# Hybrid attention and expert block on 8 cores: small loads moved to earlier stages with semaphores of their own, rotation tables ahead of the first norm, a third row-tile buffer, and the weight staging copies spread differently

**Profiler page.** One profiled execution on the slowest core, in us unless ns is written; L12 is line 12 of the kernel. 1 busy time (PEld: TensorE's weight loads), 2 busy tenths in 40 slices (PEclk: granted clock), 3 DMA queues, 4 the chain that ended last, 5 costly groups with the idle time before them and its releaser, 6 DMA issues.

```text
span 1140.0 us, 21320 instructions; the slowest of 8 cores (1098.8 to 1140.0 us)
## 1 busy us (share of the span) xinstructions
PE 754.8 (66%) x6718; PEld 457.1 (40%) x6770; DVE 434.9 (38%) x980; ACT 551.7 (48%) x919; POOL 377.5 (33%) x544
## 2 busy tenths in 40 slices
PE   0467765066887899999999946774075755675471
PEld 0244443022334555555555523333054643454341
DVE  1467775035630444544443403276411211121120
ACT  1477775035534898899877822343032312232130
POOL 1244455013312763333333100005642333333350
PEclk9999996568887998999988887886577878787885
DMA  9569865816522789999999668989659999999975
GB/s 156 126 119 149 139 119 93 116 27 105 100 37 41 114 109 111 116 113 158 111 123 125 82 179 252 326 266 149 77 146 245 248 247 262 252 247 251 266 137 104
DMA packets 58325, 175.05 MB, mean 154 GB/s; under 512 B 11413, under 2 KB 11925, under 8 KB 57685
## 3 DMA queue, kind: packets, MB, share of 16 engines
q0 software_dynamic: 27680, 90.89, 52.5%
q1 hardware_dynamic: 27081, 73.35, 23.5%
q10 hardware_dynamic: 3456, 9.44, 2.7%
HBM read 198.47 MB, written 85.71 MB: 249 GB/s over the span
## 4 chain that ended last, share of the span: by engine, by line
PE 36%; DMA 30%; issue 11%; DVE 10%; ACT 7%; POOL 3%; SPq 1%; DVEq 0%; ACTq 0%; POOLq 0%
PE pb L987 10%; DMA out<-yq,LQ 8%; DMA hs<-h_rows,LT 8%; PE pb L1003 5%; DMA X<-x 4%; ACT pbuf L1030 3%; DMA zb<-gk_b 3%; PE pb L1536 3%; DMA gcol<-g_col 3%; PE pb L698 2%; PE pb L1229 2%; DMA xt<-x 2%; POOL lists L1215 1%; DMA ent<-c_ent 1%; PE pb L678 1%
## 5 line engine op out<-in xcount | busy, mean ns | idle before, releaser
L1030 ACT ACTIVATE pbuf<-pb 128x1024 bf16<-128x1024 f32 x256 | 254.9, 1022 | 48.7 <-PE pb L987 41.2
L987 PE MATMUL pb<-qhT,khT 96*128 96x512 bf16 x512 | 165.7, 406 | 7.4 <-ACT pbuf L1030 4.2
L1003 PEld LDWEIGHTS pb<-vo,pbuf 128*128 128x128 bf16 x2048 | 102.9, 101 | 79.6 <-issue 27.1
L1585 ACT ACTIVATE xT<-pb 128x1024 bf16<-128x1024 bf16 x32 | 32.7, 1023 | 184.9 <-PE pb L1513 184.9
L1003 PE MATMUL pb<-vo,pbuf 128*128 128x65 bf16 x2048 | 111.0, 198 | 8.1 <-issue 7.5
L314 POOL DMA_DIRECT2D w_bf<-w_exp x96 | 51.8, 541 | 165.9 <-PE pb L987 113.0
L1453 POOL DMA_INDIRECT out<-yb,LT x32 | 50.9, 1590 | 159.6 <-DVE yb L1630 84.8
L1536 PE MATMUL pb<-xT,wsl 128*128 128x160 bf16 x1024 | 97.2, 258 | 0.0
L1536 PEld LDWEIGHTS pb<-xT,wsl 128*128 128x128 bf16 x1024 | 88.7, 111 | 10.9 <-issue 5.3
L1630 DVE TENSOR_SCALAR yb<-pb,LT 128x512 f32<-128x512 f32 x32 | 24.0, 751 | 141.0 <-PE pb L1547 141.0
L1229 PE MATMUL pb<-wo,hT 128*128 128x512 bf16 x248 | 65.5, 424 | 17.4 <-DVE X L1321 15.9
(11 more groups left out here) (270 smaller groups left out, 1497.2 us busy)
## 6 DMA issues: line engine op xcount, KB each, us to landing
w_bf<-w_exp POOLq DMA_DIRECT2D x96, 512.0 KB, 8.7
wsl<-w_bf SPq DMA_DIRECT2D x104, 384.0 KB, 20.9
wsl<-w_bf ACTq DMA_DIRECT2D x24, 384.0 KB, 16.3
xt<-x SPq DMA_DIRECT2D x16, 512.0 KB, 7.1
X<-x SPq DMA_DIRECT2D x16, 512.0 KB, 11.9
out<-X SPq DMA_DIRECT2D x16, 512.0 KB, 8.0
h_rows<-hb SPq DMA_DIRECT2D x16, 256.0 KB, 6.2
wo<-w_out POOLq DMA_DIRECT2D x1, 2048.0 KB
```

What stands on the lines that cost most here:

```text
L987: ins = e.matmul(PA[n % 2][:, kt * 512:(kt + 1) * 512], lhsT=khT[0:96, h, k * 128:(k + 1) * 128], rhs=qhT[0:96, h, qb * 512:(qb + 1) * 512 ...
L1003: ins = e.matmul(P[4 + par][:, q * 66:q * 66 + 65], lhsT=pbuf[m % 4][:, kt * 512 + q * 128:kt * 512 + (q + 1) * 128], rhs=vo[:, k, h, 0:65 ...
L1030: e.activation(out=pbuf[n % 4][:, :], in_=PA[n % 2][:, :], func=AF.Exp, scale=scale).then_inc(s("a_p"), 1)
L1585: e.activation(out=xT[:, i % 8, :, 0:MAIN], in_=Pb[tr_no(i) % 2][:, :].rearrange("p (c n) -> p c n", c=8), func=AF.Copy).then_inc(s("a_xT" ...
```

**Timings so far.**

- median of 3 runs: 1142.21 us (1135.25 to 1144.60)
- the profiled execution's own time: 1141.62 us
- its span on the slowest core (core 2): 1140.0 us
- projection, first instruction to the last key tile: about 0 to 197 us
- wait, then gate stage: 197 to 235 us, 235 to 353 us
- attention: 353 to 665 us
- output projection and routing: 665 to 826 us
- experts, with an extra tile of core 2 at its end: 826 to 1140 us

**Reference program.**

```
h = rms_norm(x, norm1_gain)
proj = h @ w_in                    # q,k,v,gate of GLA; low-rank decay; MLA q_down, kv_down, k_rope
A: bidirectional chunked gated linear attention (4 heads, chunks of 64), normed, times silu(gate)
B: latent attention: q and k from rms-normed low-rank parts, per-head norm, rotary on 32 of 96
   columns with cos/sin(positions * inv_freq), full softmax over 2048 keys, 8 heads
x = x + concat(A, B) @ w_out
h = rms_norm(x, norm2_gain)
group = top-1 of 4, experts = top-2 of 8 in that group; each expert is
   (silu(h @ w_gate) * (h @ w_up)) @ w_down, d_expert 256, times its routing weight
out = x + sum of the two experts
```

**Patch.**

1. The first loads have semaphores of their own: `d_id` for `ident`, `d_g1` for `g1`; `d_gm` now counts only `gm` and `gcol`, `d_pos` only positions and frequencies.
2. The row tiles rotate over three buffers `xt` instead of two.
3. On ACT, all sines stand ahead of `root(0)`; on DVE, both folds stand ahead of `scale_x(0)`.
4. POOL waits for `xt0` and `g1` before it issues `wv`, `wqb` and `wkvb`; `wqk` and `wlr` are issued at the second tile.
5. `waug` and `zb` are loaded by SP during the projection (semaphore `d_gate`). The list presets and the fill of `h2_rows` with zeros go behind the masks at the start of attention, and `sp_gate` is gone. `zb` moves to the end of the memory.
6. DVE waits for the masks at their first use instead of at the start of attention.
7. Of the 56 staging copies in attention, 8 go into the gate stage (behind every second tile of line 698), and the other 48 stand at every fifth step instead of every fourth.
8. `g2`, the router biases, `tri`, `rtc` and `ent` are loaded late in attention instead of behind the first weight loads of the output stage, and the router weights `wr` at step 200. Their buffers move ahead of the ring, and `g2`, which lay in memory that the attention still uses, moves with them. `NPRE` becomes 7 and `NRING` 9.

```
-        xt = [A("xt%d" % i, [128, D], F32) for i in range(2)]
+        xt = [A("xt%d" % i, [128, D], F32) for i in range(3)]
...
-        g2 = A("g2", [128, D], F32, at=L0)
...
-        A.reset(E1 + 16384 + 12288 * NEARLY)
+        A.reset(E1 + 16384)
+        g2 = A("g2", [128, D], F32)
...
+        W0 = A.mark()
+        A.reset(W0 + 12288 * NEARLY)
...
-            e.dma_start(out=ident[:, :], in_=ident_d[:, :]).then_inc(s("d_pos"), 16)
+            e.dma_start(out=ident[:, :], in_=ident_d[:, :]).then_inc(s("d_id"), 16)
...
-                if t >= 2:
-                    e.wait_ge(s("v_hb"), t - 1)
+                if t >= 3:
+                    e.wait_ge(s("v_hb"), t - 2)
...
+                if t == 3:
+                    e.dma_start(out=waug[96:128, :], in_=waug_d[:, :]).then_inc(s("d_gate"), 16)
+                    e.dma_start(out=zb[:, 0:4], in_=zb_d[:, :]).then_inc(s("d_gate"), 16)
...
                 if t == 0:
-                    e.wait_ge(s("d_gm"), 48)
+                    e.wait_ge(s("d_g1"), 16)
...
             e.dma_start(out=wm[:, :, :], in_=wm_d[:, :, :]).then_inc(s("d_wm"), 16)
+            e.wait_ge(s("d_xt0"), 16)
+            e.wait_ge(s("d_g1"), 16)
             e.dma_start(out=wv[:, :, :], in_=wv_d[:, :, :]).then_inc(s("d_wup"), 16)
...
+            for i in range(8):
+                e.wait_ge(s("p_g"), 2 * i + 1)
+                stage_w(e, 40 + i)
...
-            e.wait_ge(s("d_cout"), 48)
             for n in range(NST):
...
-                if n % 4 == 1 and n // 4 < 56:
+                if n % 5 == 1 and n // 5 < 48:
                     e.wait_ge(s("p_s"), n)
-                    stage_w(e, 40 + n // 4)
+                    stage_w(e, 48 + n // 5)
```

More of the change, by code:

```diff
@@ L241, in build @@
         hb2 = hbF.bitcast(BF16)
-        A.reset(E1 + 16384 + 12288 * NEARLY)
+        A.reset(E1 + 16384)
+        g2 = A("g2", [128, D], F32)
+        ent = A("ent", [128, NT, 2, 2], I32)
+        entg = ent.bitcast(F32)
+        wr = A("wr", [128, 8, 36], BF16)
+        rbias = A("rbias", [128, 36], F32)
+        tri = A("tri", [128, 128], BF16)
+        onesb = A("onesb", [128, 128], BF16)
+        rtc = A("rtc", [128, 128], F32)
+        W0 = A.mark()
+        assert W0 <= E1 + 24576
+        A.reset(W0 + 12288 * NEARLY)
         hsF = A("hs", [128, NHS, HW], F32)
@@ L279, in build @@
         hid = [A("hid%d" % b, [128, 2 * CAP], BF16) for b in range(2)]
-        ring_at = [E1 + 16384 + 12288 * k for k in range(NEARLY)]
+        ring_at = [W0 + 12288 * k for k in range(NEARLY)]
         assert ring_at[-1] + 12288 <= R0 - NT * 1024
@@ L604, in pool_proj @@
             e.memset(vo[:, :, :, 64:66], 1.0).then_inc(s("g_set"), 1)
-            e.dma_start(out=wqk[:, :, :], in_=wqk_d[:, :, :]).then_inc(s("d_wgla"), 16)
-            e.dma_start(out=wlr[:, :, :], in_=wlr_d[:, :, :]).then_inc(s("d_wgla"), 16)
-            e.wait_ge(s("d_gm"), 48)
+            e.wait_ge(s("d_gm"), 32)
             e.wait_ge(s("a_cs"), 4)
@@ L619, in pool_proj @@
                 i = t % 2
+                if t == 1:
+                    e.dma_start(out=wqk[:, :, :], in_=wqk_d[:, :, :]).then_inc(s("d_wgla"), 16)
+                    e.dma_start(out=wlr[:, :, :], in_=wlr_d[:, :, :]).then_inc(s("d_wgla"), 16)
                 for j in range(3 * t // 2, 3 * (t + 1) // 2):
@@ L1057, in dve_gla @@
                     e.wait_ge(s("p_og"), 2 * f)
+                else:
+                    e.wait_ge(s("d_cout"), 48)
                 e.tensor_tensor(out=Am[:, :, :], in0=P[6][:, :].rearrange("p (h n) -> p h n", h=4), in1=bcast_ap(mskf[:, :], [[0, 4], [1, 128]]),
@@ L1138, in pool_att @@
                     e.dma_start(out=wo[:, :, :], in_=wo_d[:, :, :]).then_inc(s("d_wo"), 16)
+                if n == 200:
+                    e.wait_ge(s("p_pv"), 192)
+                    e.dma_start(out=wr[:, :, 0:4], in_=wrg_d.ap().rearrange("(c p) n -> p c n", p=128)).then_inc(s("d_wo"), 16)
+                    e.dma_start(out=wr[:, :, 4:36], in_=wre_d.ap().rearrange("(c p) n -> p c n", p=128)).then_inc(s("d_wo"), 16)
                 pool_gla(e, n)
@@ L1150, in sp_att @@
                 e.dma_start(out=X[:, b, :], in_=x_d[b * 128:(b + 1) * 128, :]).then_inc(s(X1[b][0]), 16)
+            e.dma_start(out=g2[:, :], in_=bcast_row(g2_d, D)).then_inc(s("d_crt"), 16)
+            e.dma_start(out=rbias[:, 0:4], in_=bcast_row(brg_d, 4)).then_inc(s("d_crt"), 16)
+            e.dma_start(out=rbias[:, 4:36], in_=bcast_row(bre_d, 32)).then_inc(s("d_crt"), 16)
+            e.dma_start(out=tri[:, :], in_=tri_d[:, :]).then_inc(s("d_crt"), 16)
+            e.dma_start(out=rtc[:, :], in_=rtc_d[:, :]).then_inc(s("d_crt"), 16)
+            e.dma_start(out=ent[:, :, :, :], in_=ent_d.ap().rearrange("p (t k w) -> p t k w", t=NT, k=2)).then_inc(s("d_crt"), 16)
             e.wait_ge(s("p_pv"), 256)
@@ L1204, in pool_out @@
         def pool_out(e):
[L1205 to L1207 removed]
             e.memset(onesb[:, :], 1.0).then_inc(s("g_set"), 1)
[L1209 removed]
+            e.wait_ge(s("d_cgla"), 48)
             for q, (t0, n) in enumerate(GRP):
```

70 lines of the change are left out of this document (24 added, 46 removed).

**Effect.** Run time went down by 6.3%.

The changed kernel takes 1067.86 us in the median of 4 runs (1064.80 to 1070.89), the kernel before 1140.66 us beside it: ratio 0.9368, 95% interval 0.9336 to 0.9399. That is 72.8 us less where 64.5 were forecast, 1078 us with a range of 1062 to 1098. The profiled execution took 1068.01 us, its span is 1066.5 us on core 4; core 2, the slowest before, takes 1063.5.

The account below looks back on a forecast made before the run. The slowest core's chain of waits, many for small transfers, with DMA engines full in late stretches, was taken as the bound. Terms -12 - 1.6 - 37.7 - 3.7 - 15 + 5.5 = -64.5 took 1142.2 to 1078 us, range 1062 to 1098.

Parts of the forecast that it names:

- Start: Start of the projection: tables and first norm earlier, first `wv` matmul at 36 instead of 48.10 us; 12 us saved, 8 to 17.
- third buffer: Projection: a third row buffer removes ACT's one wait for a row tile; 1.6 us saved, 0 to 3.
- `gcol`: Start: by the skill's packet rule the tiny-row load crawls again, putting the first `wv` matmul at 37.5 instead of 36 us.
- Gap: Ahead of the gate stage: PE's idle time waiting for `zb` goes; 37.7 us saved, 37 to 38.
- Clock of the gate stage: Gate stage's first eight matmuls: nothing counted for PE's clock, 0 to 3 us; the skill's rule would give 3 us more.
- Staging copies: Copies in attention, moved and spaced wider: nothing gained, at most 5 us lost.
- Attention as a whole: Attention stage: only PE's wait at its start counted, 3.7 us saved, and nothing for the copies.
- The masks' part: Start of attention: PE's idle wait for `krt`, held back until the masks are there, goes; 3.7 us saved, 3 to 4.
- Output stage: Start of the output stage: DVE's 22.5 us wait for `ent` goes, but the first store stays behind weights; 15 us saved, 9 to 20.
- Two of its signs: Output stage: DVE's first addition to `X` within 3 us of attention's end, and PE no longer idle behind it.
- Ring slot: Expert stage: one ring slot fewer, so 23 experts' weights instead of 22 load there; 5.5 us lost, 4 to 7.
- The rival with 0.03: Attention: less rest and more transfers lower PE's granted clock to about 0.75 or below, kernel slower, 1145 us; chance 0.03.

Follow-up runs that it names:

- b_gate: The kernel before with only the gate loads moved into the projection, list presets and zero fill behind the masks: 1122.86 us, ratio 0.9677 to the kernel before.
- a_even: The changed kernel with its 8 extra gate-stage copies moved to that stage's first eight rounds, three copies per round: 1068.10 us, ratio 0.9383 to the kernel before.
- a_stage4: The changed kernel with staging copies placed as before, 56 in attention at every fourth step: 1093.49 us, ratio 0.9476 to the kernel before.
- a_crt: The changed kernel with the output stage's six small loads again behind the first weight transfers: 1075.38 us, ratio 0.9426 to the kernel before.
- b_ring9: The kernel before with 9 ring slots instead of 10, 7 instead of 8 filled ahead: 1153.08 us, ratio 0.9884 to the kernel before.
- a_ring10: The changed kernel with `g2` back in its old place and 10 ring slots, 8 filled ahead: 1079.98 us, ratio 0.9307 to the kernel before.
- the control: The changed kernel itself, unchanged, run on the same chip as the version with evened gate-stage copies: 1076.28 us, ratio 0.9461 to the kernel before.

**Why the prediction was right, and where it was not.**

- **Start.** Right in mechanism and order: tables at 4.84 (forecast 5), first scaled tile at 20.06 (20), then a wait for the up weights, with the first `wv` product at 33.31 instead of 36. The term was 2.5 us too small for core 2 (16.1 against 13.6, third buffer included) and 0.5 us for the median core; ACT no longer waits for a row tile, but no run separates the buffer.
- **`gcol`** took 11.4 us for 1 KB instead of 29.8: in the trace each of its 128 rows of 8 bytes is a packet of its own, between those of other queues. Nothing waited for it now. The Trainium skill ("DMA: Bandwidth & Descriptors", "Queues, rings and completion order") has the queues take turns packet by packet, and by that I had put the `wv` product at 37.5 us; the trace has it at 33.31, ahead of both figures.
- **Gap.** Right: 37.5 against 37.7 us on core 2 (34.9 on the median core), and b_gate shows the part alone, 37 us.
- **Clock of the gate stage.** Right at 0: with no idle time ahead, the first eight products still take 3.57 us. The idle waits of 3 to 4 us in the last projection tiles still stand ahead of it. By the Trainium skill's rule ("TensorE: Matmul & The Clock Gate", "Part 1: The HAM clock gate") as I had applied it, 3 us should have come; they did not.
- **Staging copies.** This step failed: "nothing, at most 5 us lost". It gained 17 to 21 us in attention against the old places in the same surroundings, and the runs give the cause: fewer pauses of PE (24 against 64) and less time at the lower clock behind them. I had looked at the copies only for when the last one lands and for POOL's 0.52 us. That the queue was full stood in the rows: landings of 27 to 31 us, a share of 0.86; I took it that work which waits for no transfer doesn't suffer from transfers. I had also excluded a gain without a reason.
- **Attention as a whole.** Forecast -3.7, measured -7.8 on core 2 and -11.2 on the median core. The masks' part is right: steps 2 to 10 take 9.7 instead of 13.6 us. The rest is the copies' gain less a loss in steps 10 to 50 (52.7 instead of 45.9 us). There, 2 to 3 us belong to the extra copies of the gate stage (50.4 in a_even and 50.6 in a_stage4). The rest, as I read it, is that the queue no longer drains in the gap and in the wait for the masks: b_gate, with the gap gone but the masks still awaited, has 46.3 us there and 19.7 instead of 13.6 in steps 2 to 10. That the whole sum came out near is therefore in part luck: with the old places of the copies attention would have been 5.9 us longer than before (315.8 against 309.9) instead of 3.7 shorter, and the copies' gain, forecast as 0, more than made up for it.
- **Output stage.** Right in size, -14.4 and -13.2 against -15, and in its reason for not being 22.5: the first store waits behind weights. a_crt puts the small loads at 8 to 9 us, and the slot that is no longer filled explains 4 to 7 more (b_ring9, a_ring10). Two of its signs missed. The first addition comes 6.6 us behind the end of attention and not within 3, since DVE waits 3.98 us for PE's first product; and PE still stands idle behind it, 4.40 us for the tile that waited for its `X`.
- **Ring slot.** Mis-sized: 5.5 us forecast for the expert stage, 1 to 3 by a_ring10 and 3.4 by b_ring9. Core 2 alone can't tell: its expert stage took 260.7 and 273.5 us in two profiles of the same kernel. The +6.9 us of the median core are more than the slot gives; cores 0, 4, 5 and 7 of that execution have them above all, in the control the median core has +9.0, and what else is in them stays open.
- **Slowest core.** The sum was made on core 2. It gained 76.5 us, but core 4 now ends 3.0 us behind it in the profiled execution, and over the four executions core 4 was the slowest twice, core 2 and core 7 once each.
- **Bounds.** The prediction gives 1059 to 1093 us for all bounds together. Its terms add up to 45 to 81 us saved, which is 1061 to 1097.

The rival with 0.03, slower through a lower granted clock, was right that transfers beside attention act on the clock, which none of my terms had. The change thinned them out, so it came out the other way: a higher clock (0.93 in a_ring10 against 0.84 in a_stage4 on core 1).

**What to carry to other kernels.**

A copy that nobody waits for is not free. Where the transfer engines were full here, PE paused at fixed places of its program, by all signs because its own instructions came late, and about half of these pauses also cost granted clock. Spread background copies so that the share stays below 1, from stage to stage and not within one alone, and look at their time to landing. And a prefetch that is taken out of one full stretch only pays if the stretch that receives it has room and no small transfers on its path.

**What the hardware showed that was not expected.**

- PE's pauses in attention stand at fixed places of the program and end as a packet of the queue "instruction" lands: 24 packets of 16 KB in 205 steps, 63 pauses at a full queue, none at a DMA share of 0.15. That the packet held up is PE's own program is inferred from this and from the 255 instructions of PE from one packet to the next; no run moved it.
- Bytes between two places in DRAM, which touch no engine's memory, cost attention 22 us with every fifth step and 43 us with every fourth (273.0 against 295.0 and 315.8 us, on different chips).
